# First transfers cut and reordered, head biases from one product, last norm's gain applied ahead

**Profile.** How to read it: one execution, slowest core, us unless ns; L and a number is a source line. 1 busy time by engine, 2 the same in 40 slices (tenths; PEclk the granted TensorE clock), 3 DMA queues, 4 the chain that set the end, 5 groups by cost and what they waited for, 6 DMA issues and landing times.

```text
span 1886.8 us, 28888 instructions
## 1 busy us (share of the span) xinstructions
PE 1822.2 (97%) x11400; PEld 1628.6 (86%) x11400; DVE 1114.6 (59%) x1591; ACT 889.2 (47%) x1283; POOL 26.6 (1%) x31
## 2 busy tenths in 40 slices
PE   5999999999999999999999999998999999899997
PEld 4899898789988899888879998787798988779896
DVE  4565477865545555557865554567465556656553
ACT  4343455544434544445554443465453436645351
POOL 0000010000000000001000000000000000000000
PEclk8999999999999999999999999999999999999999
DMA  6465533445555445453345545443255543335551
GB/s 249 169 215 186 182 120 127 149 177 179 179 179 188 170 179 179 168 192 109 134 156 174 185 173 189 154 140 128 91 183 195 179 154 134 112 112 179 181 180 42
DMA packets 45747, 305.27 MB, mean 162 GB/s; under 512 B 5008, under 2 KB 6032, under 8 KB 11824
## 3 DMA queue, kind: packets, MB, share of 16 engines
q1 hardware_dynamic: 45616, 303.43, 45.6%
HBM read 300.26 MB, written 3.15 MB: 161 GB/s over the span
## 4 chain that ended last, share of the span: by engine, by line
PE 81%; issue 12%; DVE 3%; ACT 2%; DMA 1%; DVEq 0%; SPq 0%; POOLq 0%; POOL 0%; ACTq 0%
PE ps L461 13%; PE ps L462 13%; PE ps L463 13%; PE ps L489 11%; PE ps L490 11%; PE ps L491 11%; PE ps L509 1%; PE ps L585 1%; PE ps L769 1%; DVE wlo L1420 1%; PE ps L793 1%; PE ps L595 1%; ACT whi L948 1%; PE ps L617 1%; PE ps L778 0%
## 5 line engine op out<-in xcount | busy, mean ns | idle before, releaser
L1420 DVE TENSOR_TENSOR wlo<-raw,whi 128x2048 fp32r<-128x2048 f32 (+2 forms) x370 | 655.6, 1781 | 495.5 <-ACT whi L948 494.4
L948 ACT ACTIVATE whi<-raw 128x2048 fp32r<-128x2048 f32 (+2 forms) x370 | 551.2, 1502 | 354.5 <-PE ps L463 248.4
L489 PE MATMUL ps<-x_hi,wlo 128*128 128x256 f32 x2048 | 586.0, 286 | 17.8 <-DVE wlo L1420 15.7
L490 PE MATMUL ps<-x_lo,whi 128*128 128x256 f32 x2048 | 582.8, 285 | 0.0
L491 PE MATMUL ps<-x_hi,whi 128*128 128x256 f32 x2048 | 582.5, 284 | 0.0
L489 PEld LDWEIGHTS ps<-x_hi,wlo 128*128 128x128 f32 x2048 | 396.0, 193 | 25.6 <-DVE wlo L1420 17.5
L490 PEld LDWEIGHTS ps<-x_lo,whi 128*128 128x128 f32 x2048 | 396.1, 193 | 0.3
L491 PEld LDWEIGHTS ps<-x_hi,whi 128*128 128x128 f32 x2048 | 396.2, 193 | 0.0
L462 PE MATMUL ps<-wlo,hid_hi 128*128 128x512 f32 x608 | 241.7, 398 | 0.0
L461 PE MATMUL ps<-whi,hid_hi 128*128 128x512 f32 x608 | 239.7, 394 | 0.0
L463 PE MATMUL ps<-whi,hid_lo 128*128 128x512 f32 x608 | 239.5, 394 | 0.0
(11 more groups left out here) (243 smaller groups left out, 1499.3 us busy)
## 6 DMA issues: line engine op xcount, KB each, us to landing
raw<-in_w SPq DMA_DIRECT2D x264, 1024.0 KB, 4.8
raw<-in_w SPq DMA_DIRECT2D x12, 768.0 KB, 4.2
raw<-in_w SPq DMA_DIRECT2D x8, 512.0 KB, 3.3
raw<-in_w SPq DMA_DIRECT2D x4, 576.0 KB, 3.6
line_scratch<-line SPq DMA_DIRECT2D x8, 256.0 KB, 3.2
raw<-in_w SPq DMA_DIRECT2D x2, 864.0 KB, 4.6
bias<-line_scratch SPq DMA_DIRECT2D x1, 1536.0 KB, 9.3
h<-in_x SPq DMA_DIRECT2D x1, 1024.0 KB, 5.3
```

Source lines behind the costliest of these rows:

```text
L489: e.matmul(o, wl, x_hi[:, c, :], start=first and n == 0 and m % 2 == 0, stop=False)
L490: e.matmul(o, wh, x_lo[:, c, :], start=False, stop=False)
L948: e.activation(w_at(whi, j, off, n), raw[:, j % RAW, off:off + n], ACT.Copy).then_inc(s_hi, count)
L1420: e.tensor_tensor(w_at(wlo, j, off, n), raw[:, j % RAW, off:off + n], f32(w_at(whi, j, off, n)), ALU.subtract).then_inc(s_lo, count)
```

**Old kernel.**

- median of the runs: 1888.47 us
- the profiled execution: 1888.56 us, span 1886.8 us
- TensorE products busy: 1822.2 us (97%)
- VectorE busy: 1114.6 us (59%)
- ScalarE busy: 889.2 us (47%)
- mean granted TensorE clock: 0.988
- TensorE busy in the first of 40 slices (47 us each): 5 tenths, all other slices but one 9
- TensorE busy in the last slice: 7 tenths

**Computes.**

```python
# first block, layer i
h = x + 0.5 * swiglu(rms_norm(x, norm_ffn1[i]), w_ffn1_in[i], w_ffn1_out[i])
# ... attention with a bias per head and distance, from rel_bias (32 buckets x 8 heads),
#     and -1e30 beyond distance 128, beside a convolution; a second ffn; an embedding
# ... second block: three attentions and an ffn of 4096 per layer
return rmsnorm(x, final_g)        # x * rsqrt(mean(x^2) + 1e-6) * final_g
```

**Patch.** At the start the constants come in two parts (the first 224 of 782 columns, then the rest), x in two halves by columns, the first weight piece in two halves. The weights of pieces 0 and 1 are split in halves, and the first of them between the transposed pairs of x. The squares of the first norm, its diagonal and the splits of pieces 0 to 4 have another order in the first ffn; `Silu` is called once on two dummy columns at the start. The head biases are one product of `rb` (32 x 8) with `oh` (32 x 512), with one line per head in 8 partitions, and one transfer writes each line 128 times. The job is taken up after eight ticks. At the end, VectorE multiplies `h` by the gain in halves of 512 columns as soon as they are there, and the row factor is applied to one half of the rows by VectorE, to the other by ScalarE.

```diff
 def halved(j):
-    return j > AHEAD and ORDER[j - AHEAD][0] in MIXERS and len(ORDER[j][2]) % 2 == 0
+    return j < 2 or j > AHEAD and ORDER[j - AHEAD][0] in MIXERS and len(ORDER[j][2]) % 2 == 0
...
+        fin = tmp[:, :].rearrange("p (t n) -> p t n", t=2)
...
             def bias_of_heads():          # tensor
-                yield
-                yield
-                for hd in range(8):
-                    b = spare(("line", hd))
-                    e.wait_ge(s_rbw, 1)
-                    e.matmul(TB[b][:, :], T1["rbw"][:, hd, :], T1["oh"][:, :], start=True, stop=True).then_inc(s_tp, 1)
-                    spare_frees(b, (s_lw, hd + 1))
+                for _ in range(8):
                     yield
+                b = spare("line")
+                e.wait_ge(s_rb, 48)
+                e.matmul(TB[b][0:8, :], T1["rb"][:, :], T1["oh"][:, :], start=True, stop=True).then_inc(s_tp, 1)
+                spare_frees(b, (s_lw, 1))
...
             def ffn1(l, f, nxt):          # scalar
...
-                use(u[0][0])
-                x_of_h(f, l, 1)
-                use(u[1][0])
-                spread(f, l)
+                if F == 0:
+                    x_of_h(f, l, 1)
+                    norm_sums(f, l, 1)
+                    high(2)
+                    spread(f, l)
+                    high(NUM[u[1][0]] + AHEAD)
+                else:
+                    ... # as before
...
+            e.wait_ge(s_ones, 1)
+            e.activation(sm2[:, 120:122], mh[:, 0:2], ACT.Silu)
             e.wait_ge(s_cst, 16)
+            x_pair("ffn1", 0, 0)
+            high(0, True)
+            x_pair("ffn1", 0, 2)
+            high(0)
             norm_sums("ffn1", 0, 0)
-            x_of_h("ffn1", 0, 0)
-            norm_sums("ffn1", 0, 1)
+            high(1)
...
+            e.wait_ge(s_rs, 13)
+            e.wait_ge(s_fg, 4)
+            e.activation(h[:, 1, :], fin[:, 1, :], ACT.Copy, scale=rsq(12, 5)).then_inc(s_fina, 1)
...
             def bias_of_heads():          # vector
-                yield
-                v = step(e.memset(T1["rbw"][:, :, :], 0.0))
-                e.wait_ge(s_dv, v)
+                for _ in range(8):
+                    yield
+                u, b = TBU["line"]
+                e.wait_ge(s_tp, u + 1)
                 e.wait_ge(s_rb, 48)
-                for hd in range(8):
-                    i = e.tensor_scalar(T1["rbw"][:, hd, :], T1["rbw"][:, hd, :], T1["rb"][:, hd:hd + 1], None, ALU.add, ALU.bypass)
-                i.then_inc(s_rbw, 1)
-                yield
-                for hd in range(8):
-                    u, b = TBU["line", hd]
-                    e.wait_ge(s_tp, u + 1)
-                    if hd:
-                        e.wait_ge(s_line, 16 * hd)
-                    e.tensor_tensor(T1["line"][:, :], TB[b][:, :], T1["msk"][:, :], ALU.add).then_inc(s_lw, 1)
-                    yield
+                e.tensor_tensor(T1["line"][:, :], TB[b][0:8, :], T1["msk"][:, :], ALU.add).then_inc(s_lw, 1)
...
             def ffn1(l, f, nxt):          # vector
...
+                if F == 0:
+                    tick()
+                    tick()
+                    x_of_h(f, l, 1)
+                    norm_done(f, l)
+                    low(2)
+                    spread(f, l)
+                    low(NUM[u[1][0]] + AHEAD)
+                    tick()
+                    tick()
...
+                        if hf == 1 and nxt == ("final", 0):      # vector, ffn2, after the residual
+                            for t in range(2):
+                                hs, gain = h[:, t, g * 512:g * 512 + 512], k2("final_g_2", 512 * g, 512)
+                                e.wait_ge(s_h, hv(*nxt, g, t))
+                                e.tensor_tensor(fin[:, t, g * 512:g * 512 + 512], hs, gain, ALU.mult).then_inc(s_fg, 1)
                 norm_done(*nxt)
...
             e.wait_ge(s_cst, 16)
-            x_of_h("ffn1", 0, 0)
-            norm_done("ffn1", 0)
+            x_pair("ffn1", 0, 0)
+            low(0, True)
+            x_pair("ffn1", 0, 2)
+            low(1)
             bg.append(bias_of_heads())
...
-            for t in range(2):
-                e.wait_ge(s_h, hv("final", 0, 1, t))
-                e.wait_ge(s_half, 13)
-                e.scalar_tensor_tensor(out=h[:, t, :], in0=h[:, t, :], scalar=rsq(12, 4 + t), in1=k2("final_g_2", 0, 1024), op0=ALU.mult,
-                                       op1=ALU.mult).then_inc(s_fin, 1)
+            e.wait_ge(s_rs, 13)
+            e.wait_ge(s_fg, 4)
+            e.tensor_scalar(h[:, 0, :], fin[:, 0, :], rsq(12, 4), None, ALU.mult, ALU.bypass).then_inc(s_fin, 1)
...
-            e.dma_start(cst[:, :], c_d).then_inc(s_cst, 16)
-            e.dma_start(h[:, :, :], x_d[0].rearrange("(t p) n -> p t n", p=128)).then_inc(s_x, 16)
-            load(AHEAD + RAW)
+            early = AT["q_norm"]
+            e.dma_start(cst[:, 0:early], c_d[:, 0:early]).then_inc(s_cst, 16)
+            xs = x_d[0].rearrange("(t p) n -> p t n", p=128)
+            e.dma_start(h[:, :, 0:512], xs[:, :, 0:512]).then_inc(s_x[0], 16)
+            n = size(ORDER[0])
+            src = w_d[0:OFFS[1]].rearrange("(p n) -> p n", p=128)
+            e.dma_start(raw[:, 0, 0:n // 2], src[:, 0:n // 2]).then_inc(s_first, 16)
+            e.dma_start(raw[:, 0, n // 2:n], src[:, n // 2:n]).then_inc(s_raw[0], 16)
+            loaded[0] = 1
+            e.dma_start(h[:, :, 512:1024], xs[:, :, 512:1024]).then_inc(s_x[1], 16)
+            load(AHEAD)
+            e.dma_start(cst[:, early:], c_d[:, early:]).then_inc(s_more, 16)
             ... # rb, oh, msk as before
-            for hd in range(8):
-                load(AHEAD + RAW + 1 + hd // 2)
-                e.wait_ge(s_lw, hd + 1)
-                e.dma_start(line_d[hd].rearrange("(p n) -> p n", p=128), T1["line"][:, :]).then_inc(s_line, 16)
-            load(AHEAD + RAW + 5)
-            e.wait_ge(s_line, 128)
+            load(2 * AHEAD + RAW)
+            e.wait_ge(s_lw, 1)
+            lines = T1["line"][:, :].rearrange("h (o n) -> h o n", o=1).to_broadcast([8, 128, 512])
+            e.dma_start(line_d.rearrange("h (p n) -> h p n", p=128), lines).then_inc(s_line, 16)
+            load(3 * AHEAD + RAW)
+            e.wait_ge(s_line, 16)
```

More of the change, by code:

```diff
@@ L267, in build @@
             ("hid_hi", [128, 22, 256], F32R), ("hid_lo", [128, 22, 256], F32R),
-            ("rb", [32, 8], F32), ("oh", [32, 512], F32), ("msk", [128, 512], F32), ("rbw", [32, 8, 128], F32), ("line", [128, 512], F32)])
+            ("rb", [32, 8], F32), ("oh", [32, 512], F32), ("msk", [8, 512], F32), ("line", [8, 512], F32)])
         F1 = scope(1, [
@@ L293, in build @@
         s_raw = [sem(f"s_raw{i}") for i in range(RAW)]
-        s_cst, s_c2, s_x, s_pt, s_rb, s_line, s_bias, s_out = (
-            sem(n) for n in ("s_cst", "s_c2", "s_x", "s_pt", "s_rb", "s_line", "s_bias", "s_out"))
+        s_cst, s_more, s_c2, s_first, s_pt, s_rb, s_line, s_bias, s_out = (
+            sem(n) for n in ("s_cst", "s_more", "s_c2", "s_first", "s_pt", "s_rb", "s_line", "s_bias", "s_out"))
+        s_x = [sem(f"s_x{i}") for i in range(2)]
         s_hi, s_lo, s_used = sem("s_hi"), sem("s_lo"), sem("s_used")
@@ L304, in build @@
         s_relu, s_r2, s_uhi, s_ulo = (sem(n) for n in ("s_relu", "s_r2", "s_uhi", "s_ulo"))
-        s_rbw, s_lw = sem("s_rbw"), sem("s_lw")
+        s_lw = sem("s_lw")
         s_pad0, s_cg, s_cth, s_cvl, s_pad, s_dgc, s_cv, s_acc3, s_acc = (
@@ L323, in build @@
             sem(n) for n in ("s_lams", "s_lame", "s_out2", "s_rot", "s_prep", "s_cq", "s_cm2", "s_cr2", "s_chi", "s_clo"))
-        s_kbr, s_mix, s_sub, s_subr, s_c, s_fin = (sem(n) for n in ("s_kbr", "s_mix", "s_sub", "s_subr", "s_c", "s_fin"))
+        s_kbr, s_mix, s_sub, s_subr, s_c = (sem(n) for n in ("s_kbr", "s_mix", "s_sub", "s_subr", "s_c"))
+        s_fg, s_fin, s_fina = (sem(n) for n in ("s_fg", "s_fin", "s_fina"))
         s_dv = sem("s_dv")
@@ L517, in x_of_h @@
                     if NORM[name, l] == 0:
-                        e.wait_ge(s_x, 16)
+                        e.wait_ge(s_x[g], 16)
                     else:
@@ L944, in high @@
                     j, off, n, count = PARTS[split[0]]
-                    e.wait_ge(s_raw[j % RAW], 16 * (j // RAW + 1))
+                    if j == 0 and off == 0:
+                        e.wait_ge(s_first, 16)
+                    else:
+                        e.wait_ge(s_raw[j % RAW], 16 * (j // RAW + 1))
                     if j >= SPLIT:
@@ L980, in norm_sums, with x_pair @@
                     junk_at[0] = (s_sq, 4 * n + 2 * g + t + 1)
+            def x_pair(name, l, c0):
+                u, b = TBU[name, l, c0]
+                for q in range(2):
+                    c = c0 + q
+                    e.wait_ge(s_tp, u + 1)
+                    e.activation(x_hi[:, c, :], TB[b][:, q * 256:q * 256 + 256], ACT.Copy, scale=gain_of(name, l, c)).then_inc(s_xhi, 1)
             def x_of_h(name, l, g):
                 for i in range(2):
```

(62 more changed lines are left out.)

**Forecast.** TensorE was taken to bound the kernel except in the first 50 us and last 10; 19 (norm product) + 5.2 (head products) + 2 (clock) + 1.2 (end) = 27.4, so 1888.5 - 27.4 = 1861 us, range 1855 to 1869.

**Effect.** Change in run time: -0.31%.

| | before | changed |
|---|---|---|
| median of the runs (20 each) | 1889.09 us | 1882.90 us |
| span of the profiled execution | 1886.8 us | 1879.4 us |
| TensorE products busy | 1822.2 us | 1807.7 us |
| mean granted clock | 0.988 | 0.988 |

The ratio is 0.9969, 95% interval 0.9959 to 0.9978: faster by 6 us, where 27 had been forecast.

A forecast was written before the change was run, and what follows sets the result against it.

The forecast's parts named there:

- Between them a busy TensorE runs the same instructions, so nothing should give this back: Between start and end: TensorE stays busy with unchanged instructions, so none of the 27.4 us gain is lost.
- The strongest way to slower: Start: the line transfer takes 52 us with weights queued behind, TensorE stands 34 us, 1895 us; slower in all 0.02.
- The norm's product 19 us earlier: Start: weight products begin at 8.5 us, the norm's diagonal is ready at 24.6, its product comes 19 us earlier.
- A clock that falls again in the short wait ahead of that product, costing 3 us: Start: TensorE's clock falls again in the remaining 2 us wait, costing 3 us; no chance of its own given.
- Five head products less and the clock, 7.2 us: Start, behind the norm product: five fewer head products save 5.2 us, the clock low from 44 to 48 gives 2.
- The end, 1.2 us: Last 10 us: two VectorE operations of 2.48 us become about 1.1, new gain products delay 0.4; net 1.2 us.
- Sum 27.4, 1861 us: Whole kernel: the gains at start and end add to 27.4 us, taking 1888.5 to 1861 us.

**Why the prediction was wrong, and what of it was right.**

The main cause is one transfer that the change adds. Eight lines of 2 KB, in eight neighbouring partitions, are written 128 times each to device memory by one transfer in the queue that also brings the weights. It ran for 44 us at 50 GB/s on half of the DMA engines, the weight piece issued behind it landed after 46 us, and TensorE stood for 19.6 us and went on at half clock for 3 us more (1.6 us lost). With the same lines read from 128 partitions instead of 8, the kernel took 1861.5 us; with eight partitions four apart, 1862.5; with the slow transfer as it is, but issued from ScalarE's queue and waited for by SyncE only behind more weights, 1861.0; as changed, 1882.9. So about 21 of the 28 us won elsewhere went there.

Point by point:

- *"Between them a busy TensorE runs the same instructions, so nothing should give this back"* (between the start and the end). This step failed: 19.6 us of standing and 1.6 us at half clock gave it back. TensorE is busy only as long as weights come, and the change puts 2 MB into the queue that brings them. I had looked at what the products of the heads cost TensorE and never priced the transfer in the sum. The diff shows the two facts that matter, that it reads eight neighbouring partitions and that weights are issued right behind it; its pace stands in no row of the kernel before, whose line transfers read 128 partitions.
- *The strongest way to slower, a line transfer as long as the old eight in series, weights queued behind it, at 1895 us.* The mechanism is the one that came, and it stood only as a remote chance (slower, 0.02). Its sizes were off: 44 us instead of 52 for the transfer, and 31 us instead of 18 of work in store (TensorE ran from 48.3 to 79.2 us behind the issue). It left out that the piece lands 2.5 us after the lines and must then be split, 4.4 us. So the piece's 46.1 us and the 4.4, less 30.9, lost 19.6 us instead of 34, and the kernel was still a little faster than before. Its ground was wrong too: 6.5 us is the longest wait of VectorE for an old transfer, while the transfers took a median of 3.2 us, so that eight of them in series would be 26 us. That it came near 44 is luck. What sets the pace is which partitions are read: eight set four apart gave 205 GB/s on about as many engines.
- *The norm's product 19 us earlier.* 18.0 us (43.58 to 25.57). The first weight product came at 10.03 instead of 8.5.
- *A clock that falls again in the short wait ahead of that product, costing 3 us.* The wait was 1.4 us, and the granted clock stayed at 1.00 from 20 to 30 us.
- *Five head products less and the clock, 7.2 us; with the norm 26.2.* In the kernel with the transfer in its own queue, the first product of the first ffn's second matrix starts at 142.5 us, against 168.2 before: 25.7 us, so 7.7 for these two together. In the changed kernel it starts at 163.8, only 4.4 us earlier. The clock was low where it was said to be, in a stretch that the rows given for it don't show: from 43.5 to 48 us it was 0.62 before, and 1.00 in the changed kernel.
- *The end, 1.2 us.* 0.6 us: from the start of the last product to the end of the span 9.9 us before and 9.3 after. VectorE and ScalarE took the 0.75 and 1.15 us that were expected, but the two stores now go out 0.4 us apart and the slower lands after 3.5 us, where before both landed within 2.7.
- *Sum 27.4, 1861 us.* With the queue freed, 28.6 us less than the kernel before on the same chip, and 1861.0. The sum fits a kernel in which that one transfer is not in the way, by luck to the last us: the end gave half of its term, and 2.3 us come from none of the terms. Between the two stretches the same work (first to last start of the second matrices' products) takes 1705.8 to 1709.6 us in the five profiles, so these 2.3 us stay unassigned.

The Trainium skill, page "SBUF — State Buffer", section "Door 1: The DMA port swizzle", has partitions 0 to 3 behind one port for transfers and 4 to 7 behind a second, at about 27 GB/s each. From its figures I estimate 54 GB/s for rows 0 to 7 and 218 for rows 0, 4, ... 28; the traces agree with 50 and 205. Its page "DMA: Bandwidth & Descriptors", section "Why a DMA increments its semaphore by 16 and not by 1", lets the slowest dimension set how many engines a transfer gets, here eight; the share of 0.46 agrees.

**What to carry to other kernels.**

A transfer that reads few neighbouring partitions can be slow for its bytes (here 50 GB/s, against 205 from as many partitions four apart), even while other engines idle; before such a transfer is put into the queue that feeds the kernel, price it by partitions, and ask what is issued right behind it. If it isn't urgent, give it a queue of its own, with the wait for it behind the work that must go on, or widen its source: either won back about 21 us here. And when one forecasts that a stretch with a busy engine keeps its time, the check is on what feeds the engine, not on what it runs.

**What the runs showed of the hardware that was not expected.**

- A packet of 2 KB from SBUF took 0.30 us when eight DMA engines read partitions 0 to 7, and 0.085 us when about as many read partitions 0, 4, ... 28.
- Two queues can share the DMA engines: with the slow transfer in ScalarE's queue, 3.0 MB of weights and 0.9 MB of lines passed in the same 20 us. In one queue, the piece behind it took 46 us to land, where the median of all pieces is 4.8; with two queues the slowest took 19.4. The Trainium skill, page "DMA: Bandwidth & Descriptors", section "Issuing engines are not separate DMA queues", says that issuing from several engines saves only issue time; here, together with a later wait in SyncE, it was worth 22 us (1882.9 to 1861.0), and the measurement decides. Its section "Queues, rings and completion order", by which each DMA engine takes turns between queues, agrees with the two queues' rows.
- The issuer can be held as well: the first weight issue behind the slow transfer kept SyncE's queue for 15.0 us and the next two for 8.9 together, where the median of such issues is 0.33 us. That the queue was full is not shown.
